# Branch projections of the merge as three products of rounded parts, two gate steps ahead of their two projections

## The chip, the cores and the metric

The program runs on one core of a Trainium2 chip. The metric is the device time of one execution in microseconds (us); lower is better. The engines are called PE (TensorE, matrix products), PEld (its weight loads), DVE (VectorE), ACT (ScalarE), POOL (GpSimd) and SP (SyncE, which here only issues DMAs). Each runs its own instructions in their written order and waits on semaphores for the others.

## What is computed

Two layers of a backbone over 384 tokens (128 context, 256 latent), model width 1024. The change lies in the merge of three token mixers:

```python
g_a, g_s, g_r = jnp.split(jax.nn.sigmoid(gates), N_BRANCH, axis=-1)
merged = (g_a * jnp.dot(o_attn, P['proj_attn'][l])
          + g_s * jnp.dot(o_sgu, P['proj_sgu'][l])
          + g_r * jnp.dot(o_rwkv, P['proj_rwkv'][l]))
x = x + gt1 * jnp.dot(merged, P['w_out'][l])
```

`gates` are 3 x 1024 columns of the input projection of `h` (1024 wide); each `o_*` is 512 wide. Ahead of the merge come attention, a spatial gating unit and a recurrent scan, whose last part is a group norm that yields `o_rwkv`. Behind it come the output projection, a norm, a router and 64 experts.

## The kernel before

All is held transposed: 128 channels on the partitions, 384 tokens along the free side. A loop on the device runs over the two layers. Weights come in chunks of 128 x 3072 floats (1.5 MB) through two rooms, `slot0` and `slot1`, that SP fills in turn; SP loads a room again once `slot_taken` of it has counted up.

Most products are not done in float32. `product()` makes three matmuls of float32r operands for each block of 128 in the contraction: activation high part by weight rest (`H_hi,W_lo`), activation rest by weight high part (`H_lo,W_hi`), high by high. The parts of a chunk of weights are made ahead of it: `round_hi` (ACT, L442) copies the room to `W_hi`, rounding, and `take_lo` (DVE, L448) writes the difference to `W_lo` and counts `slot_taken`. There are two sets of parts, used in turn. ACT may overwrite a set when `parts_used` says that PE is done with it, and PE's `release(m)` does not count at once: the count hangs on the next matmul that PE issues, whatever that is.

The merge has eight steps n, each for 128 output channels. The step's gates are three products over eight blocks (72 matmuls, into banks 0 to 2), which ACT turns into sigmoids `GT` (L814). Its branch projections are three sums of four blocks in plain float32, straight from the slot (`branches,slot`, 12 calls, each recorded as two matmuls and two weight loads), into banks 3 to 5. DVE multiplies each by its gate (L1249), adds the three (L1250, L1251) and splits the sum into `MG_hi` and `MG_lo` (L1252, L1253). PE's order is gates 0, projections 0, gates 1, projections 1 and so on. A chunk of gate weights serves one step, a chunk of projection weights two; the latter stays in its slot until PE has done the second of them. Then the output projection (`wo`) takes four chunks of two tiles each, and DVE adds them to `X` (L1259).

What sets the order around the merge: the first chunk of gates is converted while the group norm starts; the conversion of the second waits on ACT for `orwkv_ready`, the end of the group norm on DVE. Everything is written out by hand; there is no scheduler.

## Time and profile before

| | |
|---|---|
| median of 3 runs | 2417.54 us (2414.14 to 2419.82) |
| profiled execution, its own time | 2419.57 us |
| its span in the profile | 2417.8 us |
| PE busy | 2169.4 us (90%) |
| DVE, ACT, POOL busy | 1120.7, 722.1, 331.3 us |
| mean granted clock of PE | 0.938 of full speed |
| read from memory | 546.03 MB |

The profile shows one execution. A busy PE is not a PE at its peak: the recorded lengths of matmuls overlap, so what one costs is read from the distance between starts. "Idle before" is the time in which an engine did nothing ahead of an instruction, with what ended it.

### The profile page before, as it was taken

What the parts mean: (1) busy time and instruction counts of PE and PEld (TensorE: products, weight loads), DVE (VectorE), ACT (ScalarE), POOL (GpSimd) and SP (SyncE); (2) the same over time, 40 slices, a digit from 0 to 9 for tenths busy, and PEclk for the clock granted to TensorE, in tenths of its full rate; (3) what the DMA queues carried; (4) which work ended last, traced back from release to release, by engine and by line L of the source; (5) the groups of instructions that cost most, each with busy time, mean ns of one, the idle gap of its engine ahead of it and who ended that gap; (6) DMA issues with size and microseconds to landing.
All of it is one profiled execution on the core that took longest, in us unless ns stands there. A gap on an engine that the chain in (4) does not pass through costs nothing.

```text
span 2417.8 us, 49506 instructions
## 1 busy us (share of the span) xinstructions
PE 2169.4 (90%) x20482; PEld 1616.8 (67%) x20482; DVE 1120.7 (46%) x1883; ACT 722.1 (30%) x1280; POOL 331.3 (14%) x375
## 2 busy tenths in 40 slices
PE   4999989979998889999779998998799888999996
PEld 3996578857877645555479856886588774555554
DVE  1457776636324522222363676766533463222224
ACT  3423554413213112222143245543222231212121
POOL 0000022200000223332100001221000003223220
PEclk7998998979998999999889988998899989999998
DMA  7334600002235499999552345000024336898976
GB/s 297 125 121 151 245 39 7 3 1 105 105 116 198 162 356 345 351 344 362 236 204 105 133 179 189 4 7 3 27 105 157 114 147 264 334 356 314 357 299 279
DMA packets 69269, 437.94 MB, mean 181 GB/s; under 512 B 23856, under 2 KB 26800, under 8 KB 37424
## 3 DMA queue, kind: packets, MB, share of 16 engines
q1 hardware_dynamic: 37504, 381.94, 40.8%
q0 software_dynamic: 28800, 37.83, 4.7%
q10 hardware_dynamic: 2736, 14.94, 1.5%
q8 instruction: 165, 2.70, 0.5%
q14 instruction: 64, 0.52, 0.1%
HBM read 546.03 MB, written 57.93 MB: 250 GB/s over the span
## 4 chain that ended last, share of the span: by engine, by line
PE 69%; DMA 14%; DVE 10%; ACT 3%; issue 3%; SPq 0%; POOL 0%; ACTq 0%; DVEq 0%; POOLq 0%
PE ps L1463 45%; PE ps L2063 10%; DMA y_rows<-arena,mat 9%; PE ps L2086 6%; PE ps L2050 3%; DMA h_room<-weights 2%; PE ps L1982 2%; DVE W_lo L448 1%; DMA arena<-y_rows 1%; DMA slot<-weights 1%; PE ps L2001 1%; DVE arena L1236 1%; DVE arena L1148 1%; PE ps L2073 1%; DVE arena L1394 1%
## 5 line engine op out<-in xcount | busy, mean ns | idle before, releaser
L1463 PE MATMUL ps<-arena 64*64 64x64 f32 (+5 forms) x8512 | 384.1, 244 | 55.7 <-issue 19.6
L1463 PEld LDWEIGHTS ps<-arena 64*64 64x64 f32 (+3 forms) x8512 | 317.3, 147 | 115.4 <-issue 50.2
L1463 PE MATMUL ps<-H_hi,W_lo 128*128 128x384 f32 x768 | 267.2, 348 | 28.4 <-DVE H_lo L946 25.0
L2063 PE MATMUL ps<-arena 128*64 128x256 f32 x1408 | 268.4, 386 | 20.7 <-DMA h_room<-weights 16.7
L1463 PE MATMUL ps<-H_lo,W_hi 128*128 128x384 f32 x768 | 261.4, 340 | 0.0
L1463 PE MATMUL ps<-H_hi,W_hi 128*128 128x384 f32 x768 | 261.3, 340 | 0.0
L442 ACT ACTIVATE W_hi<-slot 128x3072 fp32r<-128x3072 f32 x44 | 121.9, 2771 | 375.1 <-DMA slot<-weights 168.6
L2063 PEld LDWEIGHTS ps<-arena 128*64 128x64 f32 x1408 | 155.4, 138 | 99.2 <-issue 23.1
L448 DVE TENSOR_TENSOR W_lo<-slot,W_hi 128x3072 fp32r<-128x3072 f32 x44 | 147.8, 3358 | 142.9 <-ACT W_hi L442 142.6
L549 POOL TENSOR_TENSOR arena<-arena,con 128x256 f32<-128x256 f32 x144 | 105.2, 730 | 759.4 <-ACT arena L757 578.2
L1368 DVE COPY arena<-ps 128x512 f32<-128x512 f32 x100 | 69.2, 692 | 243.9 <-DMA y_rows<-arena,mat 177.9
L2063 PE MATMUL ps<-h_room,arena 128*64 128x256 f32 x768 | 179.7, 388 | 0.0
L1463 PEld LDWEIGHTS ps<-H_hi,W_lo 128*128 128x128 f32 x768 | 146.4, 191 | 32.4 <-DVE W_lo L448 30.2
L2086 PE MATMUL ps<-arena,mat 128*64 128x512 f32 x352 | 142.0, 614 | 13.7 <-DVE mat L1384 13.7
L1375 DVE SCALAR_TENSOR_TENSOR mat<-mat,ps 128x128 f32<-128x128 f32 x100 | 34.7, 347 | 257.5 <-ACT mat L885 257.5
L1463 PEld LDWEIGHTS ps<-H_lo,W_hi 128*128 128x128 f32 x768 | 146.4, 191 | 2.2 <-issue 0.6
L1463 PEld LDWEIGHTS ps<-H_hi,W_hi 128*128 128x128 f32 x768 | 146.0, 190 | 0.0
L583 POOL DMA_INDIRECT y_rows<-arena,mat x100 | 100.5, 1005 | 305.7 <-DVE arena L1368 285.7
L863 ACT ACTIVATE arena<-ps 128x512 f32<-128x512 f32 x100 | 59.7, 597 | 258.3 <-DMA y_rows<-arena,mat 186.1
L565 POOL DMA_INDIRECT arena<-h_rows,mat x100 | 101.7, 1017 | 231.6 <-PE ps L2050 212.1
L1463 PE MATMUL ps<-branches,slot 128*128 128x384 f32 x384 | 126.4, 486 | 0.0
L2063 PE MATMUL ps<-slot,arena 128*64 128x256 f32 x640 | 126.1, 386 | 0.0
(282 smaller groups left out, 3651.6 us busy)
## 6 DMA issues: line engine op xcount, KB each, us to landing
slot<-weights SPq DMA_DIRECT2D x130, 1536.0 KB, 7.1
arena<-weights SPq DMA_DIRECT2D x92, 1536.0 KB, 10.5
h_room<-weights ACTq DMA_DIRECT2D x48, 1536.0 KB
branches<-weights ACTq DMA_DIRECT2D x24, 1536.0 KB
arena<-y_rows SPq DMA_DIRECT2D x8, 1536.0 KB, 17.7
slot<-y_rows SPq DMA_DIRECT2D x4, 1536.0 KB, 8.1
mat<-params SPq DMA_DIRECT2D x3, 1664.0 KB, 10.7
h_room<-weights SPq DMA_DIRECT2D x2, 1536.0 KB, 26.1
```

Source lines behind the costliest of these rows:

```text
L442: do(eng.activation(W_hi[m % 2][:, :], w, ACT.Copy), hi_ready)
L448: do(eng.tensor_tensor(W_lo[m % 2][:, :], slot[n % SLOTS][:, :], W_hi[m % 2][:, :].bitcast(F32), ALU.subtract), slot_taken[n % SLOTS], n / ...
L549: do(eng.tensor_tensor(BL[:, g, :].rearrange("p (u t) -> p u t", u=4), GB[:, 4 * g:4 * g + 4, :], con[:, None, m:m + HALF_P].to_broadcast( ...
L565: eng.indirect_dma_start(ROWS_IN[i % X_RING], None, h2_dram, bass.IndirectOffsetOnAxis(from_row[:, c:c + 1], 0), bounds_check=T - 1, oob_i ...
L583: eng.indirect_dma_start(y_dram, bass.IndirectOffsetOnAxis(to_row[:, c:c + 1], 0), YO[:, i % 2, :], None, bounds_check=T * TOP_K - 1, oob_ ...
L863: eng.activation(YO[:, i % 2, 0:512], ps[:, 6, :], ACT.Copy).then_inc(yo_act, 1)
L1368: eng.tensor_copy(YO[:, i % 2, 512:1024], ps[:, 7, :]).then_inc(yo_dve, 1)
L1463: mm = eng.matmul(*args, **kw)
L1982: mm = eng.matmul(ps[:, 2 + t % 2, x * 256:(x + 1) * 256], H2[:, k, t * P:(t + 1) * P], ring[x][:, k * 256:(k + 1) * 256], start=(k == 0), ...
L2050: mm = eng.transpose(ps[:, k // 4, (k % 4) * P:(k % 4 + 1) * P], ROWS_IN[i % X_RING][:, k * P:(k + 1) * P], ident)
L2063: mm = eng.matmul(ps[o, 2 + i % 2, 0:256], XT[:, i % 2, k, o], w[h][0][:, k * 256:(k + 1) * 256], start=(k == 0), stop=(k == KD - 1))
L2086: mm = eng.matmul(ps[o, 6 + q, :], hidT[:, i % 2, o], w[h][0][:, 2 * D + q * 512:2 * D + (q + 1) * 512], start=True, stop=True)
```

## The change

The projections become products of parts like the gates. The outputs of the three branches are split once: ACT copies each, rounding, to `O_hi` (three copies of 128 x 1536), DVE writes the rests to `O_lo`, in the room of the branches themselves. The projection weights go through `round_hi` and `take_lo` like all others, so the merge has twelve converted chunks in place of eight, and a slot is free when its parts are taken. PE's order is now, for each pair of steps: gates of both, then projections of both. The projections of a step wait for a new semaphore `pr_taken`, which DVE counts bank by bank, in place of `mg_ready`. The scratch room of the group norm moves. Five semaphores that count departures at the end of a layer become one.

```diff
-S_IN, S_MERGE, S_OUT, S_EXP = 0, 10, 18, 22
+S_IN, S_MERGE, S_OUT, S_EXP = 0, 10, 22, 26
...
+        O_lo = nc.alloc_sbuf_tensor_at("O_lo", [P, 3, QT, T], F32R, offset=branches_at)
...
-        E0 = A0 + 2 * QT * CVW + NT * 512
+        E0 = A0 + QT * CVW
...
             if m < S_OUT:
-                return C_MERGE + 3 * ((m - S_MERGE) // 2) + m % 2
+                return C_MERGE + m - S_MERGE
...
                 eng.wait_ge(orwkv_ready, QT)
                 round_hi(eng, do, S_MERGE + 1)
+                for b, o in enumerate((o_attn, o_sgu, o_rwkv)):
+                    do(eng.activation(O_hi[b][:, :, :], o, ACT.Copy), o_hi_ready)
                 for n in range(KD):
                     for b in range(3):
                         eng.wait_ge(g_filled, 3 * n + b + 1)
                         if n >= 2:
                             eng.wait_ge(mg_ready, n - 1)
                         do(eng.activation(GT[:, n % 2, b, :], ps[:, b, 0:T], ACT.Sigmoid), g_ready)
-                    round_hi(eng, do, S_MERGE + n + 2)
+                    first = S_MERGE + 3 * (n // 2)
+                    for m in ((first + 3, first + 4) if n % 2 else (first + 2,)):
+                        round_hi(eng, do, m)
...
                 take_lo(eng, do, S_MERGE + 1)
+                for b, o in enumerate((o_attn, o_sgu, o_rwkv)):
+                    eng.wait_ge(o_hi_ready, b + 1)
+                    do(eng.tensor_tensor(O_lo[:, b, :, :], o, O_hi[b][:, :, :].bitcast(F32), ALU.subtract), o_lo_ready)
                 for n in range(KD):
+                    first = S_MERGE + 3 * (n // 2)
+                    if n % 2 == 0:
+                        take_lo(eng, do, first + 2)
                     eng.wait_ge(g_ready, 3 * n + 3)
                     for b in range(3):
                         eng.wait_ge(pr_filled, 3 * n + b + 1)
-                        do(eng.tensor_tensor(MT[:, b, :], ps[:, 3 + b, 0:T], GT[:, n % 2, b, :], ALU.mult))
+                        do(eng.tensor_tensor(MT[:, b, :], ps[:, 3 + b, 0:T], GT[:, n % 2, b, :], ALU.mult), pr_taken)
+                        if n % 2 == 0 and b == 1:
+                            take_lo(eng, do, first + 3)
...
-                    take_lo(eng, do, S_MERGE + n + 2)
+                    if n % 2:
+                        take_lo(eng, do, first + 4)
...
-                for n in range(KD):
-                    pair, odd = n // 2, n % 2
-                    w = parts(S_MERGE + n)
+                def gates(n, m):
+                    w = parts(m)
                     for b in range(3):
                         if n:
                             eng.wait_ge(g_ready, 3 * (n - 1) + b + 1)
                         else:
                             eng.wait_ge(gn_ready, b + 1)
                         product(ps[:, b, 0:T], columns(w, b * P), tokens(0, T)).then_inc(g_filled, 1)
...
-                    w = landed(eng, raw).rearrange("p (b k n) -> p b k n", b=3, k=QT)
-                    if n:
-                        eng.wait_ge(mg_ready, n)
...
+                def projections(n, w):
+                    at_ = slice((n % 2) * P, (n % 2 + 1) * P)
+                    for b in range(3):
+                        if n:
+                            eng.wait_ge(pr_taken, 3 * (n - 1) + b + 1)
+                        else:
+                            eng.wait_ge(o_lo_ready, b + 1)
+                        product(ps[:, 3 + b, 0:T], tuple(lambda k, x=x: x[:, b, k, at_] for x in w),
+                                (lambda k: O_hi[b][:, k, :], lambda k: O_lo[:, b, k, :]), QT).then_inc(pr_filled, 1)
+
+                for pair in range(KD // 2):
+                    m = S_MERGE + 3 * pair
+                    for odd in range(2):
+                        gates(2 * pair + odd, m + odd)
+                    w = tuple(x.rearrange("p (b k n) -> p b k n", b=3, k=QT) for x in flat_parts(m + 2))
+                    for odd in range(2):
+                        projections(2 * pair + odd, w)
+                    release(m + 2)
```

The chunks of the merge are numbered m = 10 to 21 now, and those of the output projection 22 to 25.

The start of the merge on ACT. Before (`arena<-ps` is a sigmoid `GT`):

```order
L725 ACTIVATE arena<-ps,epscol 128x384 [waits gn_summed,gn_root]
L442 ACTIVATE W_hi_52<-slot 128x3072 [waits slot1_filled,parts_used,orwkv_ready,gn_root]
L814 ACT_TABLE_LOAD [waits g_filled]
L814 ACTIVATE arena<-ps 128x384 [waits hi_ready]
L814 ACTIVATE arena<-ps 128x384 [waits g_filled,g_ready] x2
```

The same place in the changed kernel:

```order
L731 ACTIVATE arena<-ps,epscol 128x384 [waits gn_summed,gn_root]
L448 ACTIVATE W_hi_53<-slot 128x3072 [waits slot1_filled,parts_used,orwkv_ready,gn_root]
L816 ACTIVATE O_hi_58<-branches 128x1536 [waits hi_ready]
L816 ACTIVATE O_hi_59<-branches 128x1536 [waits o_hi_ready]
L816 ACTIVATE O_hi_60<-branches 128x1536 [waits o_hi_ready]
L822 ACT_TABLE_LOAD [waits g_filled]
L822 ACTIVATE arena<-ps 128x384 [waits o_hi_ready]
L822 ACTIVATE arena<-ps 128x384 [waits g_filled,g_ready] x2
```

Three copies now stand between the conversion of the second chunk of gates and the first sigmoid.

On PE, the end of gates 0, the projections of step 0 and the start of gates 1, before:

```order
L1463 MATMUL ps<-H_hi,W_hi_51 128x384
L1463 MATMUL ps<-branches,slot 128x384 [waits gn_ready,slot0_filled]
L1463 MATMUL ps<-branches,slot 128x384 x3
L1463 MATMUL ps<-branches,slot 128x384 [waits gn_root]
L1463 MATMUL ps<-branches,slot 128x384 x3
L1463 MATMUL ps<-branches,slot 128x384 [waits orwkv_ready]
L1463 MATMUL ps<-branches,slot 128x384 x3
L1463 MATMUL ps<-H_hi,W_lo_54 128x384 [waits g_ready,slot1_taken]
```

And in the changed kernel (the lines left out are the rest of gates 1):

```order
L1482 MATMUL ps<-H_hi,W_hi_52 128x384
L1482 MATMUL ps<-H_hi,W_lo_55 128x384 [waits g_ready,slot1_taken]
L1482 MATMUL ps<-H_lo,W_hi_53 128x384
...
L1482 MATMUL ps<-O_hi_58,W_lo_54 128x384 [waits o_lo_ready,slot0_taken]
L1482 MATMUL ps<-O_lo,W_hi_52 128x384
```

Gates 1, with their waits for the sigmoids of gates 0 and for the second converted chunk, now come right behind gates 0; the projections of step 0 come after them.

On DVE, the first step of the merge in the changed kernel (`W_lo` is a chunk's conversion, `arena<-ps,arena` a product with its gate):

```order
L454 TENSOR_TENSOR W_lo_55<-slot,W_hi_53 128x3072 [waits hi_ready,orwkv_ready]
L1257 TENSOR_TENSOR O_lo<-branches,O_hi_58 128x1536 [waits o_hi_ready,slot1_taken]
L1257 TENSOR_TENSOR O_lo<-branches,O_hi_59 128x1536 [waits o_hi_ready,o_lo_ready]
L1257 TENSOR_TENSOR O_lo<-branches,O_hi_60 128x1536 [waits o_hi_ready,o_lo_ready]
L454 TENSOR_TENSOR W_lo_54<-slot,W_hi_52 128x3072 [waits hi_ready,o_lo_ready]
L1265 TENSOR_TENSOR arena<-ps,arena 128x384 [waits pr_filled,g_ready,slot0_taken]
L1265 TENSOR_TENSOR arena<-ps,arena 128x384 [waits pr_filled,pr_taken]
L454 TENSOR_TENSOR W_lo_55<-slot,W_hi_53 128x3072 [waits hi_ready,pr_taken]
L1265 TENSOR_TENSOR arena<-ps,arena 128x384 [waits pr_filled,slot1_taken]
```

A conversion of weights now stands between the second and the third product of an even step.

## Rows read from the trace of the kernel before

**Rows 1.** The page: its span, its chain's shares.

```profile
span 2417.8 us, 49506 instructions
...
PE 69%; DMA 14%; DVE 10%; ACT 3%; issue 3%; SPq 0%; POOL 0%; ACTq 0%; DVEq 0%; POOLq 0%
```

**Rows 2.** Chain of waits, whole span: start us, length us, what.

```profile
572.56 142.31 PE ps L1463 x672
718.42 6.06 DMA slot<-weights
...
727.43 3.37 DVE W_lo L448
732.26 30.08 PE ps L1463 x154
...
1753.66 142.31 PE ps L1463 x672
```

**Rows 3.** Chain of waits, from 710 to 770 us.

```profile
714.96 0.57 DVE arena L1249
```

**Rows 4.** Timeline of PE, 558 to 573 us: start, length, instruction.

```profile
563.14 7.90 PE L1463 MATMUL ps<-branches,slot 128*128 128x384 f32 x24
572.56 0.44 PE L1463 MATMUL ps<-H_hi,W_lo 128*128 128x384 f32 x1 [1.52 <-DVE W_lo L448]
572.84 0.33 PE L1463 MATMUL ps<-H_lo,W_hi 128*128 128x384 f32 x1
```

**Rows 5.** Timeline of PE, 584 to 594 us.

```profile
585.14 7.90 PE L1463 MATMUL ps<-branches,slot 128*128 128x384 f32 x24
592.59 0.63 PE L1463 MATMUL ps<-H_hi,W_lo 128*128 128x384 f32 x1
```

**Rows 6.** Timeline of ACT, 558 to 735 us.

```profile
566.28 2.76 ACT L442 ACTIVATE W_hi<-slot 128x3072 fp32r<-128x3072 f32 x1 [15.51 <-DVE branches L1242]
569.06 1.28 ACT L814 ACT_TABLE_LOAD   x1
570.35 1.54 ACT L814 ACTIVATE arena<-ps 128x384 f32<-128x384 f32 x3
...
702.96 0.49 ACT L814 ACTIVATE arena<-ps 128x384 f32<-128x384 f32 x1 [3.75 <-PE ps L1463]
```

**Rows 7.** Groups of ACT by shape: count, busy us, mean ns, idle before.

```profile
L604 ACT ACTIVATE arena<-X 128x512 f32<-128x512 f32 x18 | 11.3, 629 | 67.8 <-DVE X L1401 67.6
...
L655 ACT ACTIVATE branches<-arena 128x1920 f32<-128x1920 f32 x2 | 3.6, 1814 | 0.1
```

**Rows 8.** Timeline of DVE, 185 to 275 us.

```profile
189.62 1.82 DVE L989 SCALAR_TENSOR_TENSOR arena<-arena,vec,branches 128x1536 f32<-128x1536 f32 x1
```

**Rows 9.** Timeline of PE after an idle stretch, 54 to 68 us.

```profile
58.49 0.66 PE L1463 MATMUL ps<-H_hi,W_lo 128*128 128x384 f32 x1 [10.95 <-DVE H_lo L946]
...
63.04 0.34 PE L1463 MATMUL ps<-H_hi,W_hi 128*128 128x384 f32 x1
```

**Rows 10.** Timeline of PE after a longer one, 1225 to 1250 us.

```profile
1241.21 0.66 PE L1463 MATMUL ps<-H_hi,W_lo 128*128 128x384 f32 x1 [14.10 <-DVE H_lo L946]
...
1247.41 0.34 PE L1463 MATMUL ps<-H_lo,W_hi 128*128 128x384 f32 x1
```

**Rows 11.** Timeline of PE, end of merge and output projection, 713 to 742 us.

```profile
717.75 0.44 PE L1463 MATMUL ps<-MG_hi,W_lo 128*128 128x384 f32 x1 [2.89 <-DVE MG_lo L1253]
...
727.61 0.33 PE L1463 MATMUL ps<-MG_hi,W_hi 128*128 128x384 f32 x1
732.26 0.66 PE L1463 MATMUL ps<-MG_hi,W_lo 128*128 128x384 f32 x1 [4.31 <-DVE X L1259]
...
735.50 0.34 PE L1463 MATMUL ps<-MG_lo,W_hi 128*128 128x384 f32 x1
```

**Rows 12.** Waits in the experts of layer 0, 841 to 1215 us.

```profile
ACT arena L863 <- DMA y_rows<-arena,mat: 77.9, 21, 8.5
```

**Rows 13.** The same for layer 1, 2021 to 2400 us.

```profile
ACT arena L863 <- DMA y_rows<-arena,mat: 108.3, 26, 8.8
```

More of the change, by code:

```diff
@@ L137, in program @@
         con = sb("con", [P, N_CON])
+        mat_at = -(-nc.sbuf_base // 32) * 32
         mat = sb("mat", [P, N_MAT])
@@ L253, in program @@
         MT = at(22 * T, 3, T)
+        O_hi = [rounded(f"O_hi{i}", 25 * T + 4 * i * T, QT, T) for i in range(2)] + [
+            nc.alloc_sbuf_tensor_at("O_hi2", [P, QT, T], F32R, offset=mat_at + 4 * MAT["w2"])]
+        assert 33 * T <= PARTS and QT * T <= MAT["router"] - MAT["w2"]
         SC = at(0, NT, N_EXP)
@@ L308, in program @@
         pool_ready = sem("pool_ready")
-        eps_ready = sem("eps_ready")
         csil_ready = sem("csil_ready")
@@ L316, in program @@
         released = sem("released")
-        seen = {n: sem(f"seen_{n}") for n in ("pe", "act", "dve", "pool", "sp")}
+        seen = sem("seen")
         layer_sems = []
@@ L361, in program @@
         g_filled, g_ready, pr_filled, mg_ready = (lsem(n) for n in ("g_filled", "g_ready", "pr_filled", "mg_ready"))
+        o_hi_ready, o_lo_ready, pr_taken = lsem("o_hi_ready"), lsem("o_lo_ready"), lsem("pr_taken")
         wo_filled, wo_drained = lsem("wo_filled"), lsem("wo_drained")
@@ L418, in arrive, with depart @@
             eng.drain().then_inc(arrived, 1)
-        def depart(eng, name, layer):
+        def depart(eng, layer):
             eng.wait_ge(released, layer + 1)
-            eng.sem_inc(seen[name], 1)
+            eng.sem_inc(seen, 1)
         def landed(eng, n):
@@ L514, in _ @@
                 eng.wait_ge(arrived, 4 * layer + 4)
-                eng.sem_inc(seen["sp"], 1)
+                eng.sem_inc(seen, 1)
                 for s in layer_sems[len(over_sems):]:
@@ L592, in _ @@
                 arrive(eng)
-                depart(eng, "pool", layer)
+                depart(eng, layer)
         @block.scalar
@@ L902, in _ @@
                 root(do, 2)
-                depart(eng, "act", layer)
+                depart(eng, layer)
         @block.vector
@@ L1411, in _ @@
                 residual_rows(2)
-                depart(eng, "dve", layer)
+                depart(eng, layer)
         @block.tensor
@@ L1466, in matmul, with flat_parts, parts @@
                     return mm
-                def parts(m):
+                def flat_parts(m):
                     n = raw_of(m)
                     eng.wait_ge(slot_taken[n % SLOTS], n // SLOTS + 1)
-                    return tuple(w[m % 2][:, :].rearrange("p (k n) -> p k n", k=KD) for w in (W_hi, W_lo))
+                    return tuple(w[m % 2][:, :] for w in (W_hi, W_lo))
+                def parts(m):
+                    return tuple(w.rearrange("p (k n) -> p k n", k=KD) for w in flat_parts(m))
                 def product(out, w, act, k_n=KD, swap=False):
@@ L1926, in _ @@
                         product(ps[:, b, 0:T], columns(w, b * P), tokens(0, T)).then_inc(g_filled, 1)
-                    release(S_MERGE + n)
-                    raw = C_MERGE + 3 * pair + 2
-                    w = landed(eng, raw).rearrange("p (b k n) -> p b k n", b=3, k=QT)
-                    if n:
-                        eng.wait_ge(mg_ready, n)
-                    for b, o in enumerate((o_attn, o_sgu, o_rwkv)):
-                        if n == 0:
-                            eng.wait_ge(*((gn_ready, QT), (gn_root, 1), (orwkv_ready, QT))[b])
-                        for k in range(QT):
-                            mm = matmul(ps[:, 3 + b, 0:T], w[:, b, k, odd * P:(odd + 1) * P], o[:, k, :],
-                                            start=(k == 0), stop=(k == QT - 1))
-                        mm.then_inc(pr_filled, 1)
-                    if odd:
-                        owed.append(slot_taken[raw % SLOTS])
+                    release(m)
+                def projections(n, w):
[15 more added lines that the diff above has]
+                    release(m + 2)
                 eng.wait_ge(mg_ready, KD)
@@ L2116, in _ @@
                 square_sums(2)
-                depart(eng, "pe", layer)
+                depart(eng, layer)
 def constants():
```

1 line of the change is left out of this document (added).

## The prediction

> **What bounds the kernel now.** I read the page first, for who ends last: PE holds 69% of the chain that ended last, DMA 14%, DVE 10% [rows 1]. Then the chain of waits over the whole span, for the merge: in layer 0 it is one unbroken piece of PE from 572.56 us, 142.31 us long, and in layer 1 another of the same length from 1753.66 us [rows 2]. Both layers behave alike to 0.1 us, so I work out layer 0 and double it. In that piece PE never waits; what PE does there costs its full price. The chain then goes DMA 6.06 us, a conversion on ACT, one on DVE (3.37), and PE resumes at 732.26 us [rows 2]. So there are three places to price: the start of the merge, its body, and the stall in the output projection.
>
> **The body.** A gate step is 72 matmuls between 572.56 and 585.14 us, and from its second matmul (572.84) on there are 71 distances in 12.30 us, 0.173 us each [rows 4, 5]. ACT's row at 702.96 us shows the slowest step: 3.75 idle and 0.49 busy for 24 matmuls is 0.177 us [rows 6]. The 12 float32 calls take from 585.14 to 592.59 us, 7.45 us [rows 5]. Seven steps of 12.58 + 7.45 make 140.2 of the 142.31 us, so 0.3 us a step goes at the changes between the two kinds. A float32 call thus costs 7.45/12 = 0.62, with its share of the changes 0.65 us; three products of parts cost 0.52. The gain is there but small. After the change the body is 7 gate steps of 72 and 8 projections of 36: 792 matmuls, 137.2 us at 0.173 and 140.2 at 0.177. I take 137.8, as nearly all steps sit at the lower figure, against 142.31 now. That is 4.5 us less, with one more projection in it: step 0's now lies inside, where before it ran ahead of 572.56. Bounds: 2.1 to 5.1 less.
>
> The Trainium skill, FP8 and Floating Point Precision (TensorE Precision Notes), says that true FP32 is four passes through the array. By that rule at 0.173 a pass the call would cost 0.69 us and each of the 84 calls in the piece about 0.05 more than the rows give; as the rows time the calls themselves, the lower figure counts. The trace agrees with the direction only.
>
> **The start.** Now, gates 0 end about 563 us, and PE's projections of step 0 fill 563.14 to 571.0 us [rows 4]. Gates 1 wait for the second converted chunk, which hangs on the end of the group norm: ACT's copy at 566.28, DVE's rest until 572.5; PE idles 1.52 us [rows 4, 6]. After the change step 0's projections no longer stand there, so PE has nothing to do from 563.1 us on. That idling costs nothing by itself, since 572.5 is set by DVE. Two things do cost.
>
> First, gates 1 write bank 0 only after the first sigmoid of gates 0. ACT's row now has three copies of 128 x 1536 ahead of it. No such copy is in the trace; 512 elements take 0.629 and 1920 take 1.814 us [rows 7], so 1536 take 1.49, and the three with gaps of 0.03 take 4.6 us. Copy ends 569.04, copies 573.6, table load 1.28 and a sigmoid of about 0.5 [rows 6]: 575.4, and PE starts at 575.5. That is 2.9 us later than 572.56. Bounds: 2.5 to 3.3, from 0.1 us a copy either way. DVE's three rests (a 1536-wide operation takes 1.82 us [rows 8]) end about 578.2 us, before the projections want them.
>
> Second, PE has then idled 12.4 us, and it restarts slowly. After 10.95 us idle, 14 distances took 4.55 us in place of 2.42, 2.1 lost [rows 9]. After 14.10 us, 19 took 6.20 in place of 3.29, 2.9 lost [rows 10]. Their plateau is at 0.32 us, which is the 1.2 GHz level, against 0.173 at 2.4 GHz. I take 2.5 us, between the two; no reason to expect none. The Trainium skill, TensorE: Matmul & The Clock Gate (HAM oscillation), warns of just this, that idle gaps between bursts of matmuls drop the clock again; the trace agrees, and it is what speaks most against the new order.
>
> **The stall in the output projection.** Now, chunk 37 of the layer (the last projections) stays in slot 1 until PE has used it, and `slot_taken` hangs on the first matmul of the output projection at 717.75 us [rows 11]. Only then is the next chunk for that slot loaded, 6.06, and converted [rows 2]. PE's second pair of output tiles waits: last matmul of the first pair at 727.61, so free at 727.8, restart at 732.26 after 4.31 idle [rows 11]. The gap is 4.5 us, and the restart is slow too: 10 distances in 3.24 in place of 1.73 us, 1.5 lost [rows 11].
>
> Now let E be the end of the last projection. The slot is freed when the last projections' chunk is converted, during gates 7 and some 18 us before E, so the next chunk has landed. What is late next is `parts_used`: it hangs on the first output matmul, which still waits for DVE's last product and sums (717.75 after 2.89 idle [rows 11]). From that matmul: 0.4 for it, 2.8 on ACT, 3.4 on DVE, ready 6.7 us after it starts. PE works on the first pair of tiles for 727.8 - 717.75 = 10.0 us. So it is ready 3.3 us early, and the stall of 4.5 and the restart of 1.5 both go: 6.0 us. The conversions for tiles 4 and 6 keep their distance to PE. Bounds: 4.5, if the clock falls there anyway, to 6.0.
>
> **What is hidden.** Twelve conversions in place of eight cost ACT 2.8 and DVE 3.4 us each, in periods of 12.5 us of PE: about 6.6 of serial work after a set is released, ready about 5.5 us early. Their loads, about 6 us, start when the slot is taken and have 25 us. The closest is the one between products: in an even step DVE does two products (second projection sum ready 4.2 us after gates end), the conversion 3.4, then the third product 0.57 [rows 3], so `pr_taken` comes about 9.0 us after gates end; PE writes that bank again at 10.4. Cover 1.4 us. Behind that conversion are the sums and the next step's products, which the last of a pair catches up. Its own end, 8.4 us, is early for gates at 12.5. The moved scratch, the one semaphore in place of five and three more semaphore clears on SP touch nothing on the chain: nothing.
>
> **Sum per layer:** +2.9 (copies), +2.5 (restart), -4.5 (body), -6.0 (stall) = -5.1 us, bounds -6.5 and -0.4 if all fall one way; as they are independent, the bad ends seldom meet, and I take -6.5 to -3. Two layers: -10.2, -13 to -6. Made against the profiled execution's own 2419.57 us that is 2409.4. It lies 2.0 above the median of 2417.54, so the median becomes 2407.3. The experts behind are shifted whole: their loads hang on the same releases. But they are not exact: ACT waited 77.9 us for rows sent to memory in layer 0, and 108.3 in layer 1 [rows 12, 13], so I allow 4 us either way there.
>
> **The rivals.**
> - *The stall stays* (12%). If the second pair's chunk is converted more than 3.3 us later than worked out, as when ACT or the load is behind, PE waits again. At the full price the 6.0 us do not come: +0.9 a layer, 2419. For it: the count still hangs on a matmul that waits for DVE. Against: 3.3 us of cover, and no load left in the way. Outcome: no change.
> - *No slow restart* (8%). The 12.4 us gap costs no clock: -7.6 a layer, 2402. Against it are all three restarts in the rows.
> - *Slower: a bank comes free too late* (6%). DVE's conversion between products comes one conversion (3.4 us) late, because ACT's half is late or DVE is behind. It decides from the cover of 1.4 us on: then PE waits 2.0 us in each of 8 pairs, 16 us against the gain of 10.2, so 2423. For it: DVE's queue is in order, and PE waits bank by bank. Against: ACT's half ends 3.6 us after gates end, DVE needs it at 4.8.
> - *That the change does less than it says*: the parts cost as much as float32. The 0.52 against 0.62 of the rows excludes it, so it gets no chance of its own.
>
> **How the numbers follow.** The likeliest course (74%) gives 2407, its own range 2402 to 2413. A measurement here tells 0.2%, 4.8 us, from no change, so faster is below 2412.7 and slower above 2422.4. The range of 8 in 10 goes a little into the neighbours, 2400 to 2415. Faster: 0.72 of the likeliest and the 0.08, 0.80. Same: 0.12 and the 0.02 left of the likeliest, 0.14. Slower: 0.06.
>
> **What the profile after would show.** Three ACT copies near 1.49 us and a sigmoid about 575.4 us; an idle PE of 12.4 us ahead of gates 1 and some 13 to 18 distances of 0.32 us behind it; then one piece of PE near 138 us plus the restart, without a wait for DVE in it, ending near 715.8 us; the wait of 2.9 us before the output projection as now; no gap between its first and second pair, and its end about 5 us earlier than now. Wrong would be: PE waits for `pr_taken` or for `W_lo` inside the body, products of parts slower than 0.177 us with the new operands, or experts that take back or give several us.

## The result and the profile after

| | before | after |
|---|---|---|
| median | 2420.41 us (20 runs, 2412.14 to 2428.91) | 2412.66 us (20 runs, 2399.85 to 2423.34) |
| ratio after / before | | 0.996, 95% interval 0.9945 to 0.9976 |
| profiled execution, its span | 2419.57, 2417.8 us | 2417.84, 2416.0 us |
| PE, DVE, ACT busy | 2169.4, 1120.7, 722.1 us | 2149.4, 1158.0, 752.6 us |
| mean granted clock of PE | 0.938 | 0.934 |

The changed kernel is faster by 0.4%: the ratio makes it 9.7 us, its interval 5.8 to 13.3. 2407.3 us was forecast, with a range of 2400 to 2415. A second timing of the same changed kernel gave 0.997 (0.995 to 0.9989). The total thus fits. Whether the terms of the sum do is another question, and the trace answers it better than the times, because the merge repeats to 0.3 us between layers and traces of one kernel while the whole program scatters by some 20 us.

The page after, its span and its chain, against [rows 1]:

```profile
span 2416.0 us, 49938 instructions
...
PE 68%; DMA 15%; DVE 10%; issue 3%; ACT 3%; SPq 0%; POOL 0%; ACTq 0%; DVEq 0%; POOLq 0%
```

The chain of waits of the kernel after, both layers, against [rows 2] (start us, length us, what):

```profile
575.09 142.56 PE ps L1482 x792
720.52 38.62 PE ps L1482 x202
...
1756.76 142.27 PE ps L1482 x792
1901.91 38.72 PE ps L1482 x202
```

The merge is one piece of PE again and as long as before (142.31), with 792 matmuls of one kind in it where 672 of two kinds stood. Behind it, the DMA, the ACT and the DVE piece of [rows 2] are gone from the chain: the output projection is one piece, 38.62 us.

PE at the start of gates 1 (start, length, instruction, idle before):

```profile
575.09 0.66 PE L1482 MATMUL ps<-H_hi,W_lo 128*128 128x384 f32 x1 [12.50 <-ACT arena L822]
575.54 0.52 PE L1482 MATMUL ps<-H_lo,W_hi 128*128 128x384 f32 x1
575.87 0.52 PE L1482 MATMUL ps<-H_hi,W_hi 128*128 128x384 f32 x1
...
580.99 0.46 PE L1482 MATMUL ps<-H_hi,W_lo 128*128 128x384 f32 x1
581.28 0.34 PE L1482 MATMUL ps<-H_lo,W_hi 128*128 128x384 f32 x1
581.46 0.34 PE L1482 MATMUL ps<-H_hi,W_hi 128*128 128x384 f32 x1
```

PE waits 12.50 us for a sigmoid (L822) and then takes 18 distances of about 0.32 us, from 575.54 to 581.28. The granted clock tells why. Two stretches of the kernel after (columns: stretch, length, busy us and count of PE, PEld, DVE, ACT, POOL, granted clock, DMA share, GB/s):

```profile
575.10:581.20 6.10, 6.10 (x19) 6.10 (x20) 4.61 (x3) 3.62 (x3) 0.00 (x0) 0.50 0.43 180
582.00:710.00 128.00, 128.00 (x728) 128.00 (x727) 53.91 (x55) 38.13 (x31) 0.00 (x0) 1.00 0.34 124
```

The first stretch is at 1.2 GHz, the rest at 2.4. ACT over the same time, against [rows 6]:

```profile
565.83 2.76 ACT L448 ACTIVATE W_hi<-slot 128x3072 fp32r<-128x3072 f32 x1 [15.51 <-DVE branches L1252]
568.63 4.51 ACT L816 ACTIVATE O_hi<-branches 128x1536 fp32r<-128x1536 f32 x3
573.16 1.28 ACT L822 ACT_TABLE_LOAD   x1
574.45 1.54 ACT L822 ACTIVATE arena<-ps 128x384 f32<-128x384 f32 x3
```

The three copies take 4.51 us and stand wholly ahead of the first sigmoid. DVE in the first even step:

```profile
593.05 0.56 DVE L1265 TENSOR_TENSOR arena<-ps,arena 128x384 f32<-128x384 f32 x1 [10.80 <-PE ps L1482]
595.12 0.56 DVE L1265 TENSOR_TENSOR arena<-ps,arena 128x384 f32<-128x384 f32 x1 [1.52 <-PE ps L1482]
595.72 3.36 DVE L454 TENSOR_TENSOR W_lo<-slot,W_hi 128x3072 fp32r<-128x3072 f32 x1
599.11 0.56 DVE L1265 TENSOR_TENSOR arena<-ps,arena 128x384 f32<-128x384 f32 x1
```

The third product ends at 599.67. PE began projections 0 at 590.64, so it came 9.0 us after the gates, as worked out, and in time: PE did not wait in the body. PE at the start of the output projection, after:

```profile
720.52 0.44 PE L1482 MATMUL ps<-MG_hi,W_lo 128*128 128x384 f32 x1 [2.89 <-DVE MG_lo L1271]
...
721.75 0.52 PE L1482 MATMUL ps<-MG_hi,W_hi 128*128 128x384 f32 x1
```

DVE over the same time, with the conversion for the second pair of output tiles (L454) and the residual sums (L1278):

```profile
723.95 3.36 DVE L454 TENSOR_TENSOR W_lo<-slot,W_hi 128x3072 fp32r<-128x3072 f32 x1 [3.48 <-ACT W_hi L448]
...
730.84 0.87 DVE L1278 SCALAR_TENSOR_TENSOR X<-ps,mod,X 128x128 f32<-128x128 f32 x2 [2.21 <-PE ps L1482]
```

The wait of 2.89 us is as before [rows 11]. The chunk is ready at 727.3 and PE ends the first pair at about 730.8, so there is no second gap. The lengths of 0.52 us at 721.75 show that the clock falls in the first pair.

**One zero for all kernels.** In each trace I set zero at ACT's copy of the second gates chunk (566.28 before, 565.83 after). What comes before it and the experts behind it vary from run to run of one kernel; what hangs on it does not. In us behind that copy, layer 0 / layer 1:

| kernel | gates 1 begin | first output matmul | end of output projection | two layers against before | by the timed ratio (95%) |
|---|---|---|---|---|---|
| before | 6.28 | 151.47 | 196.05 / 196.11 | | |
| after | 9.26 | 154.69 / 154.41 | 193.29 / 193.11 | -5.8 | -9.7 (-13.3 to -5.8) |
| after_again | 9.25 | 154.51 | 193.20 / 193.20 | -5.8 | -7.3 (-12.1 to -2.7) |
| sig_first | 6.28 | 151.52 | 190.24 / 190.10 | -11.8 | -13.1 (-18.6 to -7.5) |
| keep_busy | 9.28 | 151.72 / 151.97 | 191.69 / 190.64 | -9.8 | -12.8 (-17.4 to -8.2) |
| f32_between | 9.25 | 163.23 / 161.56 | 200.26 / 200.26 | +8.4 | +5.6 (0.2 to 11.1) |
| order_only | 6.27 | 164.93 / 164.59 | 211.0 / 209.6 | +28.4 | +25.4 (18.9 to 31.9) |
| late_wait | 9.25 | 151.22 / 151.64 | 188.29 / 188.72 | -15.2 | -21.3 (-27.1 to -15.5) |
| plain_first_step | 6.28 | 142.82 / 144.85 | 179.86 / 183.16 | -29.1 | -26.9 (-32.5 to -21.3) |
| slot_at_once | 6.28 | 153.04 / 153.24 | 192.97 / 193.15 | -6.0 | -6.8 (-11.9 to -1.9) |
| both | 6.28 | 140.48 | 177.55 / 177.55 | -37.1 | -37.1 (-47.3 to -26.9) |

The last two columns are independent: one is read from a single trace, the other from timed runs. (The timed figures of one batch are not independent of each other, since they share the runs of the kernel before.) In eight rows of ten the first lies inside the interval of the second; `after` lies on its edge, and late_wait misses it by 0.3 us. The timed gain is 0.8 to 6 us larger than the merge's in eight rows and smaller in one, so a few us from outside the merge are not excluded, but the traces show no such place. The merge of this change gained 5.8 us, not the forecast 10.2.

### The profile page after: what moved, and what is told of

Its sections match the earlier page's. It is cut to its first block, busy times and chain, and to the rows that moved or that the text cites. A ratio compares the mean times of both kernels' runs of the same rounds, so it can differ in the third digit from the quotient of the medians.

```text
span 2416.0 us, 49938 instructions
## 1 busy us (share of the span) xinstructions
PE 2149.4 (89%) x20674; PEld 1647.8 (68%) x20674; DVE 1158.0 (48%) x1897; ACT 752.6 (31%) x1294; POOL 331.3 (14%) x375
## 3 DMA queue, kind: packets, MB, share of 16 engines
q8 instruction: 167, 2.74, 0.5%
## 4 chain that ended last, share of the span: by engine, by line
PE 68%; DMA 15%; DVE 10%; issue 3%; ACT 3%; SPq 0%; POOL 0%; ACTq 0%; DVEq 0%; POOLq 0%
PE ps L1482 46%; DMA y_rows<-arena,mat 11%; PE ps L2090 9%; PE ps L2113 5%; PE ps L2077 2%; DMA h_room<-weights 2%; PE ps L2009 2%; DMA arena<-y_rows 1%; PE ps L2028 1%; DVE arena L1246 1%; DVE arena L1158 1%; DVE arena L1413 1%; PE ps L2100 1%; PE ps L1622 1%; DVE W_lo L454 1%
## 5 line engine op out<-in xcount | busy, mean ns | idle before, releaser
L454 DVE TENSOR_TENSOR W_lo<-slot,W_hi 128x3072 fp32r<-128x3072 f32 x52 | 174.6, 3359 | 140.5 <-ACT W_hi L448 140.1
L448 ACT ACTIVATE W_hi<-slot 128x3072 fp32r<-128x3072 f32 x52 | 144.2, 2773 | 290.5 <-PE ps L1482 216.8
L1482 PEld LDWEIGHTS ps<-H_hi,W_lo 128*128 128x128 f32 x768 | 147.9, 193 | 52.0 <-issue 27.1
L2077 PEld LDWEIGHTS ps<-con,arena 128*128 128x128 f32 x800 | 85.8, 141 | 38.8 <-issue 38.8
```

What stands on the lines that cost most here:

```text
L448: do(eng.activation(W_hi[m % 2][:, :], w, ACT.Copy), hi_ready)
L454: do(eng.tensor_tensor(W_lo[m % 2][:, :], slot[n % SLOTS][:, :], W_hi[m % 2][:, :].bitcast(F32), ALU.subtract), slot_taken[n % SLOTS], n / ...
L1482: mm = eng.matmul(*args, **kw)
L2077: mm = eng.transpose(ps[:, k // 4, (k % 4) * P:(k % 4 + 1) * P], ROWS_IN[i % X_RING][:, k * P:(k + 1) * P], ident)
```

## The experiments

Theory A: the whole effect is the merge's, by four terms: gates 1 begin later behind the copies, a slow restart behind the long idle, a body of cheaper matmuls, a stall that goes. Theory B: one of these is something else, or time comes from elsewhere. The kernels of one batch (the first four; the next four; the last alone) were timed on one chip against the same runs of the kernel before. The edits are against the changed kernel unless said otherwise.

**sig_first**: the copies behind the first sigmoids.

```diff
-                for b, o in enumerate((o_attn, o_sgu, o_rwkv)):
-                    do(eng.activation(O_hi[b][:, :, :], o, ACT.Copy), o_hi_ready)
                 for n in range(KD):
...
+                    if n == 0:
+                        for b, o in enumerate((o_attn, o_sgu, o_rwkv)):
+                            do(eng.activation(O_hi[b][:, :, :], o, ACT.Copy), o_hi_ready)
```

> The changed kernel, but ACT makes the three sigmoids of gates 0 ahead of its three copies of the branches. Theory A (the copies on ACT hold up gates 1 through the sigmoid of bank 0): PE starts gates 1 when the second chunk is converted, 6.28 us after ACT begins to copy that chunk and not 9.26, so 3.0 us a layer earlier, 6.0 us in all; the idle stretch shrinks from 12.5 to 9.5 us and the slow restart stays, with 13 to 18 distances of 0.32 us. Against the kernel before the merge then ends 5.8 us a layer earlier. Theory B (the copies only move, and DVE's rests of the branches, which now start later, hold up the projections instead): the start of gates 1 moves by 3.0 us but PE waits for them ahead of the first projections, and nothing is gained.

Measured: 2407.33 against 2419.24 us, 0.9946 (0.9923 to 0.9969). ACT now goes on with the sigmoids at once:

```profile
561.97 2.76 ACT L448 ACTIVATE W_hi<-slot 128x3072 fp32r<-128x3072 f32 x1 [15.50 <-DVE branches L1253]
564.75 1.28 ACT L820 ACT_TABLE_LOAD   x1
566.04 1.54 ACT L820 ACTIVATE arena<-ps 128x384 f32<-128x384 f32 x3
567.61 4.51 ACT L823 ACTIVATE O_hi<-branches 128x1536 fp32r<-128x1536 f32 x3
```

Gates 1 begin 6.28 us behind the copy, as before the change, and all behind them comes 3.0 us sooner. The copies' term is shown, at 2.98 us a layer. Theory B's wait ahead of the first projections is not there.

**keep_busy**: PE does 66 more matmuls behind gates 0, whose results are not used, so that it does not idle.

```diff
                         product(ps[:, b, 0:T], columns(w, b * P), tokens(0, T)).then_inc(g_filled, 1)
+                    if n == 0:
+                        eng.wait_ge(gn_root, QT)
+                        for i in range(66):
+                            matmul(ps[:, 7, 0:T], columns(w, 0)[0](i % KD), tokens(0, T)[0](i % KD), start=True, stop=True)
```

> The changed kernel with 66 further products of parts behind gates 0, whose sum is not used; they fill 11.6 of the 12.5 us for which PE idles there. They change no result and shorten no wait. Theory A (the restart behind the idle stretch is slow because the clock fell): gates 1 start when they did, and the body of the merge (792 matmuls) takes 2.6 to 2.9 us less than 142.56, about 139.8, so 5.5 us less in all. Theory B (the first matmuls behind the wait are slow for another reason, as new operands or the traffic of ACT and DVE beside them): the slow distances stay and the time is that of the changed kernel.

Measured: 2408.22 us, 0.9947 (0.9928 to 0.9966). PE and the chain of this kernel:

```profile
570.32 0.41 PE L1482 MATMUL ps<-H_hi,W_lo 128*128 128x384 f32 x1 [2.29 <-ACT arena L822]
570.58 0.33 PE L1482 MATMUL ps<-H_lo,W_hi 128*128 128x384 f32 x1
570.75 0.34 PE L1482 MATMUL ps<-H_hi,W_hi 128*128 128x384 f32 x1
```

```profile
570.32 139.56 PE ps L1482 x792
712.76 39.98 PE ps L1482 x202
```

Gates 1 start as late as in the changed kernel (9.28) but at full clock, and the same 792 matmuls take 139.56 us, not 142.56 or the 142.38 of after_again. The slow restart is shown, at 2.7 to 3.0 us a layer. More work on PE made the merge shorter (-9.8 us against -5.8 in the table; the intervals of the timed ratios overlap). The output projection of this layer took 39.98 us and not 38.6, because there PE ran at half the clock from the first matmul behind the 2.89 us wait, for 19 distances of 0.32 us; in layer 1 it took 38.7. The same run shows what the body costs with no restart in it: 139.6 us, 0.176 a matmul, and not the 137.8 forecast.

**f32_between**: one small float32 matmul (128 x 64, result unused) behind every product of the merge. Before, float32 projections stood between the gate steps and the distance in most of these was 0.173; after, it is 0.176. The question is whether the change of kind resets it.

```diff
                         product(ps[:, b, 0:T], columns(w, b * P), tokens(0, T)).then_inc(g_filled, 1)
+                        if n == 0 and b == 0:
+                            eng.wait_ge(gn_root, QT)
+                        matmul(ps[:, 7, 0:HALF_P], ident, ones[:, 0:HALF_P], start=True, stop=True)
...
                                 (lambda k: O_hi[b][:, k, :], lambda k: O_lo[:, b, k, :]), QT).then_inc(pr_filled, 1)
+                        matmul(ps[:, 7, 0:HALF_P], ident, ones[:, 0:HALF_P], start=True, stop=True)
```

> The changed kernel with a small float32 matmul (64 columns, result not used) behind each of the 48 products of a merge. In the kernel before, five of seven gate steps ran at 0.1734 us a matmul and two at 0.1766; in the changed one all do at about 0.176. Theory A (an unbroken row of products of parts settles at the slower distance, and a float32 matmul between sets it anew): most stretches show 0.1734, 0.003 us less over 792 matmuls or 2.2 us a layer, against about 0.25 us for each small one, 12 us: slower than the changed kernel by some 20 us in all. Theory B (the distance hangs on something else, as the operands or other engines): all stretches keep 0.1766, and the kernel is slower by some 24 us. The distances in the trace decide, not the total.

Measured: 2425.94 us, 1.0023 (1.0001 to 1.0046). The result is mixed. Of the six gate products from 602 to 628 us, the first, right behind projections, has 22 distances of 0.1766, and the other five have 0.1733 (the first distance behind each small matmul left out). The other two pairs of steps show the same, and so do all three of layer 1. In step 1 before them the distance is 0.1766 in layer 0 and 0.1734 in layer 1, and the projections have 0.175 to 0.176 throughout. So most gate products went to the lower distance, as A said, but no projection did, and neither theory had this pattern. By the table this kernel is 14 us slower than the changed one, where both theories had 20 or more: the extra matmuls cost more than they could win, so this is a probe and no remedy. The distance does depend on what stands around a product, but the rule is not found.

**order_only**: the kernel before with PE's new order (and the semaphores `pr_taken` and `seen` that go with it in the changed kernel); projections stay float32 and straight from the slot.

```diff
...
+                for pair in range(KD // 2):
+                    gates(2 * pair)
+                    gates(2 * pair + 1)
+                    raw = C_MERGE + 3 * pair + 2
+                    w = landed(eng, raw).rearrange("p (b k n) -> p b k n", b=3, k=QT)
+                    projections(2 * pair, w)
+                    projections(2 * pair + 1, w)
+                    owed.append(slot_taken[raw % SLOTS])
```

> The kernel before with the new order alone: gates of two steps, then their projections, still in float32 straight from the slot, with the new semaphore for each bank. No copies of the branches, no further conversions. Theory A (the order costs an idle PE and a slow restart at the start, and the split is what pays): gates 1 start 6.28 us behind ACT's copy as before, but after 9.5 idle us; the body is 504 matmuls of parts and 96 float32 calls, 504 x 0.175 + 96 x 0.62 + 1.2 for the changes and 2.5 for the restart = 151.4 us against 142.31, and the stall in the output projection stays, as the last projections hold their slot: +9 us a layer, about 18 us slower than before. Theory B (the order itself gains, since fewer changes between kinds and fewer waits make up for it): within 5 us of the kernel before.

Measured: 2446.36 us, 1.0105 (1.0078 to 1.0132). The sign is A's, but it lost 25 us by the ratio (27 by the medians) and not 18. The chain of this kernel shows a cycle that was not in the expectation, once a pair:

```profile
595.83 6.61 DMA slot<-weights
602.51 2.78 ACT W_hi L444
605.38 3.37 DVE W_lo L450
608.79 28.42 PE ps L1465 x121
637.43 6.80 DMA slot<-weights
```

The slot is free only at the next matmul behind the projections, and load, ACT and DVE then take 13 us, more than the one gate step (12.5) that covers them. PE waits 0.9 to 1.1 us ahead of each further pair in layer 0 and 0.5 to 0.8 in layer 1, and the stall in the output projection is still there, 4.90 and 4.46 us. So the order alone is a loss. It pays only together with the parts, because they free the slot early. In layer 0 its gate steps 2 to 7, in pairs behind float32 projections, all have the distance of 0.1733, and step 1, behind gates 0 with only an idle time between, has 0.1766. In layer 1 step 1 has 0.1733, and steps 3 and 5, each the second of its pair, have 0.1766.

**after_again**: the changed kernel once more, with the second batch.

> The changed kernel once more, unaltered, for a second profile and more timed runs. Its merge and output projection came out 2.8 and 3.0 us a layer shorter than before in the first pair of profiles, 5.7 us in all, while the medians differ by 7.8 and the ratio says 9.7. Theory A (the merge gives 5.7 and the rest is the scatter of the stages that the change does not touch): the same lengths of the merge to 0.3 us, and a difference of medians of 4 to 9 us. Theory B (the experts gain too, as they start earlier): the experts' part, 424.4 and 428.1 us in the profile of before, is shorter by 2 us or more a layer in this profile.

Measured: 2415.85 against 2422.3 us, 0.997 (0.995 to 0.9989). Its merge is that of the first trace to 0.2 us in each column of the table, and the same -5.8 us in all.

**late_wait**: the first tile of the output projection waits for the last of the eight `MG` blocks (DVE's eighth sum, or "fused chunk") only at the matmuls that read it.

```diff
-                eng.wait_ge(mg_ready, KD)
+                eng.wait_ge(mg_ready, KD - 1)
+                def merged(x):
+                    def block(k):
+                        if k == KD - 1:
+                            eng.wait_ge(mg_ready, KD)
+                        return x[:, k, :]
+                    return block
...
-                            tuple(lambda k, x=x: x[:, k, :] for x in (MG_hi, MG_lo))).then_inc(wo_filled, 1)
+                            tuple(merged(x) if n == 0 else (lambda k, x=x: x[:, k, :]) for x in (MG_hi, MG_lo))).then_inc(wo_filled, 1)
```

> The changed kernel, but the first output tile waits for DVE's eighth sum only ahead of its last block, and not ahead of its first matmul. Theory A (the 2.89 us wait and the slow restart behind it are on the path): no gap between merge and output projection, no distances of 0.32 us in it; 2.9 and 1.6 us less a layer, 9 us in all less than the changed kernel. Theory B (what comes free there is given back, as the second pair of output tiles then waits for its converted chunk, which is no earlier): a gap of up to 3 us ahead of the third output tile, and 3 us or less gained in all.

Measured: 2402.06 us, 0.9912 (0.9888 to 0.9936). PE goes on without a pause:

```profile
716.14 0.34 PE L1482 MATMUL ps<-O_hi,W_hi 128*128 128x384 f32 x1
716.32 0.34 PE L1482 MATMUL ps<-MG_hi,W_lo 128*128 128x384 f32 x1
716.50 0.34 PE L1482 MATMUL ps<-MG_lo,W_hi 128*128 128x384 f32 x1
```

and the output projection takes 37.07 us in place of 38.6 to 38.7: the 2.89 us wait and 1.6 us of slow restart are both gone. The changed kernel, then, still paid a slow restart behind the first gap of the output projection, after it had lost the second.

**plain_first_step**: step 0's projections again in plain float32 and between gates 0 and gates 1, where PE has nothing else to do; `O_hi` behind the sigmoids, `O_lo` behind step 0's products.

```diff
...
+                def plain_first(raw):
+                    w = landed(eng, raw).rearrange("p (b k n) -> p b k n", b=3, k=QT)
+                    for b, o in enumerate((o_attn, o_sgu, o_rwkv)):
+                        eng.wait_ge(*((gn_ready, QT), (gn_root, 1), (orwkv_ready, QT))[b])
+                        for k in range(QT):
+                            mm = matmul(ps[:, 3 + b, 0:T], w[:, b, k, 0:P], o[:, k, :], start=(k == 0), stop=(k == QT - 1))
+                        mm.then_inc(pr_filled, 1)
...
                         gates(2 * pair + odd, m + odd)
+                        if pair == 0 and odd == 0:
+                            plain_first(raw_of(m + 2))
...
-                    for odd in range(2):
+                    for odd in range(1 if pair == 0 else 0, 2):
```

> The changed kernel with step 0's projections in plain float32 ahead of gates 1, as they were before, where PE otherwise idles; the sigmoids of gates 0 ahead of ACT's copies; all other projections in products of parts. Theory A (the terms add: 3.0 for the copies, 2.8 for the restart, 36 matmuls at 0.176 taken out of the body): gates 1 start 6.28 us behind ACT's copy, at 0.173 to 0.176 from the first, and the body is 756 matmuls, 133.5 us, perhaps 0.8 us of wait for the fourth chunk in it; 11.4 us a layer less than the changed kernel, 22.8 in all, some 28 us less than before. Theory B (DVE, which now has products, rests and a conversion in a row, becomes late): PE waits ahead of the projections of step 1 for several us, and half or more of the gain is lost.

Measured: 2393.83 us, 0.9889 (0.9866 to 0.9912). In layer 0 the first output matmul stands at 142.82, 11.9 us sooner than after the change. In layer 1 it stands at 144.85. PE at the start of gates 1, layer 0 and layer 1, tells them apart:

```profile
564.76 0.44 PE L1485 MATMUL ps<-H_hi,W_lo 128*128 128x384 f32 x1 [1.80 <-DVE W_lo L454]
565.04 0.33 PE L1485 MATMUL ps<-H_lo,W_hi 128*128 128x384 f32 x1
...
1736.32 0.45 PE L1485 MATMUL ps<-H_hi,W_lo 128*128 128x384 f32 x1 [2.98 <-DVE W_lo L454]
...
1737.81 0.51 PE L1485 MATMUL ps<-H_hi,W_hi 128*128 128x384 f32 x1
```

In layer 0 PE idled 1.80 us and stayed at full clock; in layer 1 it idled 2.98 us, and from the ninth matmul on their length is 0.51: the low clock. Against sig_first the early projections win 17.3 us (-29.1 against -11.8).

**slot_at_once**: the kernel before, with the last projections' slot given back as soon as PE is done, and not at the next matmul.

```diff
-                    if odd:
+                    if odd and pair == KD // 2 - 1:
+                        eng.drain().then_inc(slot_taken[raw % SLOTS], 1)
+                    elif odd:
                         owed.append(slot_taken[raw % SLOTS])
```

> The kernel before, but PE counts the slot of the last projections free when they end, and not with the first matmul of the output projection. Theory A (the stall of 4.5 us in the output projection hangs on this count, by a load of 6.1 us and two conversions): the load starts about 3.5 us earlier, the stall shrinks to about 1.2 us, and with it some or all of the slow restart of 1.5 us goes; 3.5 to 5 us a layer, 7 to 10 in all less than before. Theory B (the stall hangs on DVE's residuals, to which the trace puts it down): the stall stays at 4.3 us and nothing is gained.

Measured: 2416.15 us, 0.9972 (0.9951 to 0.9992). PE of this kernel, last projections and the first two pairs of output tiles:

```profile
702.53 7.90 PE L1463 MATMUL ps<-branches,slot 128*128 128x384 f32 x24
713.33 0.44 PE L1463 MATMUL ps<-MG_hi,W_lo 128*128 128x384 f32 x1 [2.89 <-DVE MG_lo L1253]
...
724.55 0.41 PE L1463 MATMUL ps<-MG_hi,W_lo 128*128 128x384 f32 x1 [1.06 <-DVE X L1259]
```

The stall shrank from 4.31 to 1.06 us, and the restart behind it is fast. That shows the stall's cause in the kernel before: the count that hangs on the next matmul. This small edit took the output projection from 44.6 to 39.9 us. The body was 1.6 to 1.8 us a layer longer here, since gates 1 came after 2.74 us of idle (1.52 and 1.78 before) and began slowly. In layer 0 that is not the edit's work, which stands behind the body: PE had begun the projections of step 0 4.4 us ahead of ACT's copy and not 3.1 to 3.4, for a reason that the runs do not show. Even so this one edit to the kernel before gained as much in the merge, 6.0 us, as the whole change, 5.8.

**both**: late_wait and plain_first_step together. The wait that moves is late_wait's, ahead of the eighth block of the first tile.

> The two edits that gained most, together: the projections of the first step in plain float32 between gates 0 and gates 1, the copies O_hi behind the sigmoids, and the wait on the fused chunk of the second pair put behind the first fifteen of its sixteen products' blocks. Theory A (the merge is bound by TensorE alone and the edits lie at different places of it): what each gained adds up. A layer loses the 2.89 us idle ahead of the output projection and the 1.6 us slower restart behind it, and nothing else, so about 9 us in all less than the kernel with the plain first step, some 2385 us where the kernel before has 2422: ratio near 0.985. Gates 1 begins 6.28 us behind ScalarE's copy of the second chunk, the output projection at once behind the last product, and it takes about 37 us. Theory B (with the pause of TensorE gone, the vector engine's chain from the last product to the second fused chunk is late): the wait comes back inside the output projection, a gap of about 1 to 2.9 us ahead of the eighth block, and the kernel stands within 4 us of the one with the plain first step alone.

Measured: 2383.2 against 2424.54 us, 0.9847 (0.9805 to 0.9889). Its chain:

```profile
568.45 13.00 PE ps L1485 x72
...
588.34 151.39 PE ps L1485 x850
```

The body from gates 2 on and the whole output projection are one piece. The parts add up nearly, as A said: -29.1 of plain_first_step and the 9.4 that late_wait gained on the changed kernel make -38.5, and -37.1 came, 18.5 us a layer. What is left in the merge is a gap of 0.65 us (0.59 in layer 1) ahead of gates 2: the second half of its chunk's conversion on DVE (3.37 us) follows ACT's half (2.78), and that starts only behind the last sigmoid of gates 1.

## Why the prediction came out as it did

**The start, +2.9 forecast, +2.98 measured.** Gates 1 begin 9.26 us behind the copy (9.2 forecast), and a copy of 1536 elements takes 1.48 us (1.49 worked out from 512 and 1920). The Trainium skill, ScalarE: Activation LUTs (What ACT_TABLE_LOAD costs), gives 186 ns and 0.833 ns an element for such a copy, an estimate of 1.47 us; the trace agrees within 0.02 us. sig_first undoes the term alone.

**The slow restart, +2.5 forecast, +2.8 measured** by keep_busy (2.7 to 3.0 over the layers and traces), at the upper of its bounds of 2.1 and 2.9. The number of slow distances, 18, is inside the 13 to 18 too. The Trainium skill, TensorE: Matmul & The Clock Gate (HAM oscillation), says that idle gaps between bursts of matmuls cool the clock; after, keep_busy and late_wait agree, with 2.8 us behind one such gap and 1.6 behind the other.

**The stall, -6.0 forecast, -5.98 measured** (44.58 to 38.60 us). slot_at_once and the chain after give the mechanism: the slot is free early, the next limit is `parts_used`, and that chunk was ready 3.5 us before PE ended the first pair (3.3 forecast).

**The body, -4.5 forecast, -2.7 measured: this step failed.** The sum took 137.8 us for 792 products, "as nearly all steps sit at the lower figure". In the kernel before that is so for its gate steps: distances are 0.1733 in five of seven and 0.1766 in two (windows are below). After, the gate products from step 2 on are at 0.1766 and the projections at 0.1754; over 736 distances from 582.16 to 711.86 us the mean is 0.1762. That makes 139.6 us, as keep_busy has it, 1.8 us a layer more than was taken. The error was to carry the figure over: the lower one was measured between float32 projections, and these are what the change removes. Why the distance then rises is not shown. The bound at the higher figure, 140.2 us, was near the truth.

**The sum.** +2.98, +2.8, -2.7 and -5.98 make -2.9 a layer, against -5.1 forecast; two layers give -5.8, as their ends do in the table. Of the 4.4 us between forecast and merge, the body is 3.6, the restart 0.6 and the start 0.2. The timed ratio does not decide between them: its interval, -5.8 to -13.3, holds the forecast -10.2 and touches -5.8. The median fell in the range (2412.66 in 2400 to 2415) with this one step wrong. That was luck in part: the merge gained 5.8 us, just outside the stated range of 6 to 13 for two layers, while the medians of 20 runs lie 7.8 us apart, and the forecast started from 2417.54, the median of three runs, where 20 runs give 2420.41. Only the traces show that the step was wrong.

**What was to be hidden was.** The conversions, the loads and `pr_taken` cost nothing: PE has no wait in the body in either layer. The third product of an even step ends 9.0 us after the gates, and PE writes that bank again at 601.17 (36 and 24 matmuls behind 590.64), so the cover is 1.5 us where 1.4 was forecast.

**The rivals.** The stall stays: no, the chain has no such piece. No slow restart: no, granted clock 0.50 for 6.1 us. A bank comes free too late: no. The experts: ACT's waits for rows in them, against [rows 12, 13], were

```profile
ACT arena L873 <- DMA y_rows<-arena,mat: 96.8, 24, 8.1
...
ACT arena L873 <- DMA y_rows<-arena,mat: 122.3, 27, 8.1
```

19 and 14 us more than in the trace before. Yet this part as a whole, from the norm behind the merge to the load of the rows that the experts wrote (`arena<-y_rows`), took 427.31 us in layer 0 and 428.66 in layer 1, against 424.35 and 428.12 before, and 428.21 and 426.16 in after_again: most of the longer waits is hidden. The two layers together are 3.5 and 1.9 us longer than in the one trace before, within the 4 us that were allowed. Single traces cannot tell that from scatter; the timed gains, larger than the merge's, speak against a loss there.

## What to carry to other kernels

Before a step is moved out of a place where its engine had nothing else to do, price the hole that it leaves: here the old place of the first projections was free, and putting them back there was worth 17 us over sig_first, three times what the whole change gained in the merge. Where a count hangs on an engine's next instruction, look at what that instruction waits for. And a duration per instruction measured in one mix of work is, in another mix, a bound and not a value.

## What the runs showed of the hardware

**Two distances at one clock.** For a matmul of one shape, 128 x 384 of float32r parts, starts mostly stand 0.1733 or 0.1766 us apart. Four gate steps of the kernel before (columns as above):

```profile
594.00:605.00 11.00, 11.00 (x65) 11.00 (x64) 4.13 (x5) 3.76 (x3) 0.00 (x0) 1.00 0.71 286
...
634.00:645.80 11.80, 11.80 (x69) 11.80 (x68) 4.80 (x6) 3.76 (x3) 0.00 (x0) 1.00 0.68 268
654.00:666.00 12.00, 12.00 (x71) 12.00 (x70) 5.95 (x6) 2.66 (x3) 0.00 (x0) 1.00 0.00 0
...
694.00:706.00 12.00, 12.00 (x69) 11.87 (x68) 5.95 (x6) 3.18 (x3) 0.00 (x0) 1.00 0.00 1
```

The first and third run at 0.1733, the second and fourth at 0.1767. The granted clock is 1.00 in all, and both distances occur with DMA busy and with DMA idle, so neither is the cause. The higher one comes back in turn: in the kernel before in every third gate step (4 and 7 in layer 0, 3 and 6 in layer 1) and, from the fourth output tile on, in every second tile. f32_between shows that the instructions between products matter for it. But a float32 call ahead is neither needed for the lower distance nor enough for it. Gates 2 and 3 of the kernel after, and of plain_first_step's layer 0, where only parts run too but a wait of 0.36 us stands ahead of them:

```profile
604.00:628.00 24.00, 24.00 (x137) 24.00 (x136) 8.85 (x7) 7.75 (x7) 0.00 (x0) 1.00 0.37 124
...
585.00:609.00 24.00, 24.00 (x141) 24.00 (x140) 9.30 (x7) 7.99 (x7) 0.00 (x0) 1.00 0.50 187
```

The first runs at 0.1766 and the second at 0.1733; the same steps of plain_first_step's layer 1, behind a wait of 0.59 us, run at 0.1767. Gates 1 of after_again, behind nothing but idle time, end at 0.1733, and those of both, behind float32 calls, run at 0.1767. What sets the distance stays open. The Trainium skill, TensorE: Matmul & The Clock Gate (Back-to-back issue gap), gives, for a matmul by itself, N/1.2 ns at the low clock, an estimate of 0.320 us for 384 columns, and N/2.4 + 2.5 ns at the high one, an estimate of 0.1625. The trace agrees with the first (0.32) and differs from the second by 0.011 to 0.014 us; the measured distances decide.

**A short idle time can cost clock too.** Ahead of gates 1, idle times of 1.52 to 1.80 us (before, both, plain_first_step's layer 0) and of 2.29 us (keep_busy) were followed by full clock, and those of 2.74, 2.75 and 2.98 us (slot_at_once, plain_first_step's layer 1) by some ten distances of 0.32 us that cost about 1.6 us. The 2.7 to 2.9 us ahead of the output projection cost 1.6 us in most traces, 2.9 us in layer 0 of keep_busy (39.98 us for that projection), and nothing in layer 0 of plain_first_step and of f32_between (37.04 and 37.03 us), so the length of the idle time alone does not decide it. Where it does cost, a wait of 3 us is really one of 4.5, and late_wait had all of it back by starting on what was ready.
